# The last combine adds the residual by an identity product, and square and scaling read the accumulators tile by tile

## The edit

In `pe_last_tile` TensorE adds each 128 x 512 piece of `xres` to the scattered piece by a product of the f32 identity with it, accumulated in the same PSUM bank. The combine now goes token tile by token tile, 4 banks to a tile and two tiles in flight. `dve_last_combine` is gone; the square and the scaling read 1024 columns at a time out of PSUM. The gain row is loaded as one row and spread over the partitions by TensorE and copied by ScalarE, in place of a broadcasting DMA. All four down products of the last expert come ahead of the combine. `w_down` is laid out so that each half of a slab is contiguous in a partition.

```diff
--- before.py
+++ after.py
@@ -176 @@
 def buffers(nc, es, t):
     arena = es.enter_context(nc.sbuf_tensor("arena", [P, ARENA_BYTES // 4], F32))
-    banks = [es.enter_context(nc.psum_tensor("pb%d" % i, [P, 512], F32)) for i in range(8)]
-    t.bk = [b[:, :] for b in banks]
-    t.bkb = [b[:, :].bitcast(BF16) for b in banks]
+    t.pb = es.enter_context(nc.psum_tensor("pb", [P, 8 * 512], F32))[:, :]
+    t.bk = [t.pb[:, i * 512:(i + 1) * 512] for i in range(8)]
+    t.bkb = [b.bitcast(BF16) for b in t.bk]
     t.xres = Carver(arena, O_X, O_MIX).take(NT * D, F32).rearrange("p (i d) -> p i d", i=NT)
     a = Carver(arena, O_CONST, O_MISC)
@@ buffers
...
+    t.g3row = Carver(arena, O_FREE + 8192, O_CONST).take(D, F32)[0:1, :]
...
@@ -329 @@
     h.dma_start(out=t.g2b, in_=t.g2.partition_broadcast(P)).then_inc(s.d_g2, 16)
     h.wait_ge(s.gu, 4 * (NE - 1) + 1)
-    h.wait_ge(s.d_last, 16)
-    h.dma_start(out=t.g3b, in_=t.g3.partition_broadcast(P)).then_inc(s.d_g3, 16)
+    h.dma_start(out=t.g3row, in_=t.g3.rearrange("(o d) -> o d", o=1)).then_inc(s.d_g3, 16)
     for i in range(NT):
-        h.wait_ge(s.ob, i + 1)
+        h.wait_ge(s.ob, 2 * i + 2 if i < NT - 1 else 2 * i + 1)
         if i < NT - 1:
             h.dma_start(out=t.out[i * P:(i + 1) * P, :], in_=t.xres[:, i, :]).then_inc(s.d_o, 16)
         else:
             h.dma_start(out=t.out[i * P:(i + 1) * P, 0:1024], in_=t.xres[:, i, 0:1024]).then_inc(s.d_o, 16)
-            h.wait_ge(s.ob, i + 2)
+            h.wait_ge(s.ob, 2 * i + 2)
             h.dma_start(out=t.out[i * P:(i + 1) * P, 1024:D], in_=t.xres[:, i, 1024:D]).then_inc(s.d_o, 16)
     h.wait_ge(s.d_o, 16 * (NT + 1))
@@ -437 @@
     n = 6 * NE - 1
     slab_read(h, s, n - NRING)
-    for half, sem in ((0, s.d_ring[n % NRING]), (1, s.d_last)):
-        cols = slice(half * 512, half * 512 + 512)
-        h.dma_start(out=t.ring[n % NRING].rearrange("p (c n) -> p c n", c=KH)[:, :, cols],
-                    in_=t.w_down[NE - 1, 1].rearrange("p (c n) -> p c n", c=KH)[:, :, cols]).then_inc(sem, 16)
+    for q, sem in ((0, s.d_ring[n % NRING]), (1, s.d_last)):
+        cols = slice(q * 4096, (q + 1) * 4096)
+        h.dma_start(out=t.ring[n % NRING][:, cols], in_=t.w_down[NE - 1, 1, :, cols]).then_inc(sem, 16)
@@ -614 @@
 def pe_down(h, t, s, e, nb):
     dh, nn = nb // 2, nb % 2
     n = 6 * e + 4 + dh
-    w = t.ring[n % NRING].rearrange("p (c n) -> p c n", c=KH)
+    w = t.ring[n % NRING].rearrange("p (q c n) -> p q c n", q=2, c=KH)
     if e == NE - 1 and nb == 3:
         h.wait_ge(s.d_last, 16)
     else:
@@ -625 @@
     pe_rot_free(h, s, job)
     ins = None
     for c in range(KH):
-        ins = h.matmul(t.bk[4 + job % 2], lhsT=t.hidT[:, c, :], rhs=w[:, c, nn * 512:(nn + 1) * 512],
+        ins = h.matmul(t.bk[4 + job % 2], lhsT=t.hidT[:, c, :], rhs=w[:, nn, c, :],
                        start=(c == 0), stop=(c == KH - 1))
     ins.then_inc(s.dp, 1)
-def pe_last_combine(h, t, s, nb):
-
-    h.wait_ge(s.st, NE)
-    h.wait_ge(s.ylast, nb + 1)
-    for i in range(NT):
-        k = 8 * nb + i
-        if k >= 4:
-            h.wait_ge(s.xc, 32 * (NE - 1) + k - 3)
-        h.matmul(t.bk[k % 4], lhsT=t.ST[(NE - 1) % 2][:, i * P:(i + 1) * P], rhs=t.Yb[:, nb * 512:(nb + 1) * 512],
-                 start=True, stop=True).then_inc(s.cp, 1)
+def pe_last_tile(h, t, s, i):
+
+    if i == 1:
+        h.wait_ge(s.ylast, 4)
+    for nb in range(4):
+        if i == 0:
+            h.wait_ge(s.ylast, nb + 1)
+        if i >= 2 and nb % 2 == 0:
+            h.wait_ge(s.ob, 2 * (i - 2) + nb // 2 + 1)
+        bank = t.bk[4 * (i % 2) + nb]
+        cols = slice(nb * 512, (nb + 1) * 512)
+        h.matmul(bank, lhsT=t.ST[(NE - 1) % 2][:, i * P:(i + 1) * P], rhs=t.Yb[:, cols], start=True, stop=False)
+        ins = h.matmul(bank, lhsT=t.ident_f, rhs=t.xres[:, i, cols], start=False, stop=True)
+        if nb % 2 == 1:
+            ins.then_inc(s.cpl, 1)
 def pe_program(h, t, s):
@@ -752 @@
             pe_gather(h, t, s, e + 1, 2)
             pe_gather(h, t, s, e + 1, 3)
-    pe_down(h, t, s, NE - 1, 0)
-    pe_down(h, t, s, NE - 1, 1)
-    pe_last_combine(h, t, s, 0)
-    pe_down(h, t, s, NE - 1, 2)
-    pe_last_combine(h, t, s, 1)
-    pe_down(h, t, s, NE - 1, 3)
-    pe_last_combine(h, t, s, 2)
-    pe_last_combine(h, t, s, 3)
+    h.wait_ge(s.one, 2)
+    h.wait_ge(s.d_g3, 16)
+    for q in range(4):
+        h.matmul(t.bk[q], lhsT=t.one_row, rhs=t.g3row[:, q * 512:(q + 1) * 512], start=True, stop=True).then_inc(s.g3p, 1)
+    for nb in range(4):
+        pe_down(h, t, s, NE - 1, nb)
+    h.wait_ge(s.st, NE)
+    h.wait_ge(s.xc, 32 * (NE - 1))
+    h.wait_ge(s.g3a, 4)
+    for i in range(NT):
+        pe_last_tile(h, t, s, i)
@@ -881 @@
     h.activation(out=t.rs[:, 28:29], in_=t.ss[:, 28:29], func=AF.Sqrt, scale=1.0 / D, bias=EPS)
-    act_last_down(h, t, s, 0)
-    act_last_down(h, t, s, 1)
+    for q in range(4):
+        h.wait_ge(s.g3p, q + 1)
+        h.copy(out=t.g3b[:, q * 512:(q + 1) * 512], in_=t.bk[q]).then_inc(s.g3a, 1)
     for nb in range(4):
-        for i in range(NT):
-            k = 8 * nb + i
-            h.wait_ge(s.xc, 32 * (NE - 1) + k + 1)
-            if k >= 4:
-                h.wait_ge(s.sq3, k - 3)
-            h.activation(out=t.XeT[:, 4 * (k % 4):4 * (k % 4) + 4, :].rearrange("p k s -> p (k s)"),
-                         in_=t.xres[:, i, nb * 512:(nb + 1) * 512], func=AF.Square,
-                         accum_out=t.ss4[:, i, nb:nb + 1]).then_inc(s.sq3, 1)
-            if nb < 2 and i == 3:
-                act_last_down(h, t, s, nb + 2)
-            if nb == 3 and i >= 1:
+        act_last_down(h, t, s, nb)
+    for i in range(NT):
+        for hf in range(2):
+            k = 2 * i + hf
+            h.wait_ge(s.cpl, k + 1)
+            if k >= 2:
+                h.wait_ge(s.sq3, k - 1)
+            lo = 2048 * (i % 2) + 1024 * hf
+            h.activation(out=t.XeT[:, 8 * (k % 2):8 * (k % 2) + 8, :].rearrange("p k s -> p (k s)"),
+                         in_=t.pb[:, lo:lo + 1024], func=AF.Square,
+                         accum_out=t.ss4[:, i, hf:hf + 1]).then_inc(s.sq3, 1)
+            if hf == 0 and i >= 1:
                 act_final_root(h, t, s, i - 1)
     act_final_root(h, t, s, NT - 1)
@@ -1121 @@
                     scalar2=None, op0=ALU.mult).then_inc(s.y, 1)
-def dve_last_combine(h, t, s):
-    h.wait_ge(s.xc, 32 * (NE - 1))
-    for nb in range(4):
-        for i in range(NT):
-            k = 8 * nb + i
-            h.wait_ge(s.cp, 32 * (NE - 1) + k + 1)
-            x = t.xres[:, i, nb * 512:(nb + 1) * 512]
-            h.tensor_tensor(out=x, in0=t.bk[k % 4], in1=x, op=ALU.add).then_inc(s.xc, 1)
-
-
 def dve_final_sum(h, t, s, i):
-    h.wait_ge(s.sq3, 24 + i + 1)
-    h.reduce_sum(out=t.ss[:, 20 + i:21 + i], in_=t.ss4[:, i, :], axis=AX.X).then_inc(s.ssum3, 1)
+    h.wait_ge(s.sq3, 2 * i + 2)
+    h.reduce_sum(out=t.ss[:, 20 + i:21 + i], in_=t.ss4[:, i, 0:2], axis=AX.X).then_inc(s.ssum3, 1)
 def dve_program(h, t, s):
@@ -1195 @@
                             op=ALU.mult).then_inc(s.hid, 1)
         if e + 1 < NE:
             dve_select(h, t, s, e + 1)
+        else:
+            h.memset(t.one_row, 1.0).then_inc(s.one, 1)
         if e < NE - 1:
             for nb in range(4):
                 dve_down(h, t, s, e, nb)
-    dve_last_combine(h, t, s)
-
-
-    h.wait_ge(s.d_g3, 16)
-    dve_final_sum(h, t, s, 0)
+    h.wait_ge(s.g3a, 4)
     for i in range(NT):
-        if i + 1 < NT:
-            dve_final_sum(h, t, s, i + 1)
+        dve_final_sum(h, t, s, i)
         h.wait_ge(s.rs3, i + 1)
         h.reciprocal(out=t.rstd[:, 20 + i:21 + i], in_=t.rs[:, 20 + i:21 + i]).then_inc(s.rstd3, 1)
         h.wait_ge(s.rstd3, i + 1)
-        for cols in (slice(0, D),) if i < NT - 1 else (slice(0, 1024), slice(1024, D)):
-            h.scalar_tensor_tensor(out=t.xres[:, i, cols], in0=t.xres[:, i, cols], scalar=t.rstd[:, 20 + i:21 + i],
+        for hf in range(2):
+            cols = slice(1024 * hf, 1024 * hf + 1024)
+            lo = 2048 * (i % 2) + 1024 * hf
+            h.scalar_tensor_tensor(out=t.xres[:, i, cols], in0=t.pb[:, lo:lo + 1024], scalar=t.rstd[:, 20 + i:21 + i],
                                    in1=t.g3b[:, cols], op0=ALU.mult, op1=ALU.mult).then_inc(s.ob, 1)
@@ -1244 @@
     x = f(x)[0]
     by_k = lambda w: f(f(w)[0].reshape(NE, 2, 8, P, DE).transpose(0, 1, 3, 2, 4).reshape(NE, 2, P, 8192))
-    by_c = lambda w: f(f(w)[0].reshape(NE, KH, P, 2, 1024).transpose(0, 3, 2, 1, 4).reshape(NE, 2, P, 8192))
+    by_c = lambda w: f(f(w)[0].reshape(NE, KH, P, 2, 2, 512).transpose(0, 3, 2, 4, 1, 5).reshape(NE, 2, P, 8192))
     ident, iota, tri, ones = _consts()
     xpad = np.concatenate([np.zeros((HALO, D), np.float32), x], axis=0)
     pscale = f(f(pool_scale)[0].reshape(8, P).T)
```

(2 more changed lines are left out.)

## The computation

```python
def rmsnorm(x, g):
    xf = x.astype(jnp.float32)
    y = xf * lax.rsqrt(jnp.mean(xf * xf, axis=-1, keepdims=True) + EPS)
    return (y * g.astype(jnp.float32)).astype(x.dtype)

def expert_block(args):
    xb, e = args
    hid = jax.nn.silu(xb @ w_gate[e]) * (xb @ w_up[e])
    return hid @ w_down[e]

# 32 experts, two per token; x is (8192, 2048)
x = x + hierarchical_moe(h2, ...)        # weighted sum of the two experts' rows
return rmsnorm(x, norm_final_g)
```

## Where the time went without the edit

| | |
|---|---|
| median of three runs | 2799.8 us |
| lowest, highest | 2757.25, 2805.8 us |
| profiled execution: its time, its span | 2756.67 us, 2755.6 us |
| mean granted TensorE clock of its slowest core | 0.840 of full speed |
| PE busy | 2044.0 us (74%) |
| DVE busy | 1031.5 us (37%) |
| ACT busy | 314.0 us (11%) |
| DMA bytes, mean rate | 466.70 MB, 169 GB/s |
| chain of waits: PE, DVE, ACT | 61%, 18%, 2% |

### Its profile

One profiled execution on the slowest core, in us unless ns is written; L12 is line 12 of the kernel. 1 busy time (PEld: TensorE's weight loads), 2 busy tenths in 40 slices (PEclk: granted clock), 3 DMA queues, 4 the chain that ended last, 5 costly groups with the idle time before them and its releaser, 6 DMA issues.

```text
span 2755.6 us, 30741 instructions; the slowest of 8 cores (2743.9 to 2755.6 us)
## 1 busy us (share of the span) xinstructions
PE 2044.0 (74%) x11272; PEld 970.0 (35%) x11272; DVE 1031.5 (37%) x1485; ACT 314.0 (11%) x601; POOL 140.6 (5%) x269
## 2 busy tenths in 40 slices
PE   7989898777777776776776766777677677677674
PEld 3444444344333332332333333333333333333331
DVE  5433114434333333333333333333333333333336
ACT  4111222110000000000000000000000000000003
POOL 1111000000000000000000000000000000000000
PEclk9999999888888888888888888787888888888877
DMA  7999795999999999999999999999999999999996
GB/s 179 133 144 141 117 140 116 188 189 187 188 186 187 187 172 172 172 173 171 173 171 172 172 173 173 172 172 173 172 173 172 172 173 171 173 173 173 173 172 184
DMA packets 40432, 466.70 MB, mean 169 GB/s; under 512 B 5713, under 2 KB 8017, under 8 KB 12625
## 3 DMA queue, kind: packets, MB, share of 16 engines
q0 software_dynamic: 36368, 445.24, 95.2%
q1 hardware_dynamic: 3922, 19.52, 2.1%
HBM read 884.79 MB, written 25.17 MB: 330 GB/s over the span
## 4 chain that ended last, share of the span: by engine, by line
PE 61%; DVE 18%; issue 8%; another core or an unknown queue 7%; DMA 3%; ACT 2%; DVEq 1%; ACTq 0%; SPq 0%; POOLq 0%
PE pb L609 23%; DVE arena L1101 15%; PE pb L628 10%; PE pb L585 10%; PE pb L487 7%; PE pb L554 5%; PE pb L684 4%; DMA arena<-w_in 2%; DVE arena L1109 1%; ACT arena L805 1%; PE pb L743 1%; DVE arena L1194 1%; PE pb L565 1%; DVEq L1099 1%
## 5 line engine op out<-in xcount | busy, mean ns | idle before, releaser
L1101 DVE TENSOR_TENSOR arena<-pb,arena 128x512 f32<-128x512 f32 x992 | 647.4, 687 | 686.2 <-PE pb L554 649.0
L609 PE MATMUL pb<-arena 128*128 128x512 bf16 x2048 | 639.5, 482 | 92.0 <-DMA arena<-w_gate 75.1
L554 PE MATMUL pb<-arena 128*128 128x512 bf16 x992 | 416.4, 435 | 275.8 <-DVE arena L1101 272.7
L609 PEld LDWEIGHTS pb<-arena 128*128 128x128 bf16 x2048 | 242.7, 120 | 462.5 <-issue 344.3
L628 PE MATMUL pb<-arena 128*128 128x512 bf16 x1024 | 285.2, 441 | 132.4 <-DMA arena<-w_down 132.4
L1120 DVE TENSOR_SCALAR arena<-pb,arena 128x512 bf16<-128x512 f32 x124 | 93.1, 750 | 575.7 <-PE pb L628 575.7
L554 PEld LDWEIGHTS pb<-arena 128*128 128x128 bf16 x992 | 97.3, 98 | 578.0 <-issue 556.1
L585 PE MATMUL pb<-arena 128*128 128x128 bf16 x4096 | 284.9, 237 | 2.1 <-DVE arena L1109 2.1
L585 PEld LDWEIGHTS pb<-arena 128*128 128x128 bf16 x4096 | 276.5, 108 | 17.0 <-issue 2.2
L487 PE MATMUL pb<-arena 128*128 128x512 bf16 (+1 forms) x1408 | 240.2, 328 | 20.2 <-DMA arena<-w_in 17.0
L628 PEld LDWEIGHTS pb<-arena 128*128 128x128 bf16 x1024 | 110.1, 111 | 282.9 <-issue 208.6
(11 more groups left out here) (110 smaller groups left out, 683.5 us busy)
## 6 DMA issues: line engine op xcount, KB each, us to landing
arena<-w_up POOLq DMA_DIRECT2D x64, 2048.0 KB, 66.4
arena<-w_down POOLq DMA_DIRECT2D x63, 2048.0 KB, 66.7
arena<-w_gate POOLq DMA_DIRECT2D x56, 2048.0 KB, 66.5
arena<-w_in POOLq DMA_DIRECT2D x32, 512.0 KB, 20.9
early<-w_gate POOLq DMA_DIRECT2D x32, 512.0 KB, 25.8
arena<-early POOLq DMA_DIRECT2D x8, 2048.0 KB, 56.4
arena<-xh SPq DMA_DIRECT2D x8, 1024.0 KB, 17.7
arena<-w_out POOLq DMA_DIRECT2D x4, 2048.0 KB, 22.3
```

Source lines behind the costliest of these rows:

```text
L554: h.matmul(t.bk[4 + job % 2], lhsT=t.ST[eb][:, i * P:(i + 1) * P], rhs=t.Yb[:, nb * 512:(nb + 1) * 512], start=True, stop=True).then_inc(s ...
L609: ins = h.matmul(t.bk[b0 + nh], lhsT=t.XeT[:, kk, :], rhs=w[:, k8, nh * 512:(nh + 1) * 512], start=(kk == 0), stop=(kk == KD - 1))
L1101: h.tensor_tensor(out=x, in0=t.bk[4 + job % 2], in1=x, op=ALU.add).then_inc(s.xc, 1)
```

## Forecast, written ahead of the run

VectorE bound the old tail; in the new combine, products and late banks set the pace: start 2715.5, plus 42 us of tiles, plus 5 and 4, about 2766.5, 11 us more. On the 2799.8 median: 2811 us, range 2758 to 2832.

## On the chip

The kernel needs nearly the same time, 0.41% more.

The median of the changed kernel is 2798.21 us (2768.41 to 2825.33, six runs), that of the kernel before, with three more runs beside it, 2761.39 us (2757.25 to 2805.8, six runs). Two of the six runs before and three of the six after had a lower clock on one or both dies and are left out of the comparison; the others give a ratio of 1.0041, 95% interval 1.0021 to 1.0061, so 11 us slower (2768.41, 2771.12 and 2773.65 us against 2757.25, 2758.92, 2760.02 and 2762.76). The profiled execution took 2768.41 us, its span is 2767.4 us.

A forecast was written before the change was run, and what follows sets the result against it.

The forecast's parts named there:

- The pace of 5.5 us a tile: Combine, six later tiles: two pieces' products 2.25 us, square 1.2, root and reciprocal 0.7, half scaling 1.24, near 5.5 us.
- The first two tiles at 4.5 us: Combine's start: two tiles at TensorE's own cost, four pieces of 1.12 us each, 4.5 us a tile.
- 5 + 4 us behind the products: End of the tail: last square, root and two half scalings add 5 us, the last store 4.
- The combine's start: Before the first combine product: last half slab lands near 2713.6 us, eight down products bring the start to 2715.5.
- all 19.4 us of additions: VectorE in the tail: the change removes its 32 additions, which take 19.4 us.
- A warm start worth 2 us: Last expert's down products: starting them warm may return 2 us of the forecast loss.
- A half clock for the whole combine: Opposite danger, whole combine at half clock: 9 us a tile and about 2840 us; slower by over 2% got 0.03.
- an f32 product of one pass: Combine's f32 products at 0.45 us: pace 4 us a tile, stores end near 2748, time about 2792 us.

## Looking back

### Why the prediction failed on the time and held on the tail

**Main cause.** The change loses 11 us (ratio 1.0041) by two orders of work. One: ScalarE takes each token tile's root behind the next tile's first square, so the scaling that frees the tile's PSUM banks comes late, and six of eight tiles take 5.46 us where TensorE's products need 4.3. With the root moved up behind its own tile's second square, and nothing else, the stretch from the first combine product to the end falls from 50.9 to 42.2 us. Two: all four down products of the last expert stand ahead of the combine, so no combine work fills the wait for the last half slab. That order alone, put into the kernel before, lengthens its tail, from the last expert's down transposes to the end, from 55.4 to 62.3 us. The gains do not cover both: from the first combine product to the end, the kernel with four downs first and the old combine takes 46.5 us, the one with the new combine and an early root 42.2, so the new combine itself is worth 4.3 us (a difference between two kernels that also differ in the gain load and the layout of `w_down`). The late root takes 8.7 back, the downs first 6.9, which sums to 11.3 of the 12.9 us by which the mean tail grew, from 55.4 to 68.3. The remaining 1.6 us were not traced; the wait before the combine alone differs by more between the cores of one execution (14.4 to 19.7 us).

**The forecast time.** It was 11 us on top of 2799.8 us, 2811 us. The difference was right: 11.3 us between the means of the runs compared (2759.7 and 2771.1 us). The base was the failed step. 2799.8 us was the median of three runs, 2757.25, 2799.8 and 2805.8, and six runs gave 2761.39; set against that, 2811 claims 1.8% slower where 0.41% was measured. The profiled execution lay beside it at 2756.67 us, and the sum had been made on its span: 2766.5 us was forecast there and 2767.4 measured. That these agree to 0.9 us is partly luck. From the landing of the last half slab to the end 52.9 us was forecast and 52.5 measured on that core, 53.6 on the mean of eight; the landing itself was taken as unchanged and came 1.2 us later. The range 2758 to 2832 held the median of 2798.21, but it would have held that of the kernel before, 2761.39, too.

**The pace of 5.5 us a tile.** Right in mechanism and size: 5.46. It came from walking through the root's place in ScalarE's program, with durations from the old rows (its terms add up to 5.4). The f32 product was put at 0.9 us by halving 1.79, taken where neighbouring products ran at the half clock; it took 0.86.

**The first two tiles at 4.5 us, and 5 + 4 us behind the products.** The tiles took 4.3 each, and from the end of the products to the end of the core passed 8.7 us.

**The combine's start.** Forecast as the landing of the last half slab plus 1.9 us of products. It held in kind, but the lag was 2.0 us only on the three cores where TensorE had waited for the slab 1.1 us or less, and 2.5 to 3.5 us on the five where it had waited 2.3 us or more and the granted clock was 0.50 in part of the last down product or all of it. The prediction did not name the loss of overlap as a loss; it was inside its sum. Its own account of what the change removes (all 19.4 us of additions) therefore reads too well: the first of them had run inside the wait for the slab.

**A warm start worth 2 us.** Wrong. The four products that spread the gain over the partitions, ahead of the down products, were hoped to keep the clock up for them. They began at the full clock, but on the slowest core the granted clock fell to 0.50 at 2705.7 us, in their fourth (4.54 us for the four), and stayed there for the first 5 us of the down products. Besides, the landing sets the combine's start, so hardly anything could be won there: with the gain products taken away the stretch from the landing to the end was the same, 53.5 us against 53.6.

**A half clock for the whole combine, or an f32 product of one pass.** Neither came: the granted clock was 1.00 from 2717 to 2759 us, and a product has two records of 0.43 us. The price of the one-pass case was also summed wrongly. With 0.45 us less for each of the two products in a turn, 5.5 us becomes 4.6, not 4; and even at 4 us a tile the products end at 2747.5 us, the stores 9 us behind them at 2756.5 and not at 2748, which gives 2801 us and not 2792.

Open: the layout of `w_down` and of the last two half loads was not tried alone. On the slowest core the last half landed 61.4 us after its issue against 63.9 before, but over the eight cores it was 63.9 on the mean against 63.0 before (61 to 65 in both), so no gain of it shows. Nor was the old order of the down products put back into the changed kernel: its 6.9 us were measured in the kernel before.

### What to carry to other kernels

Where tiles cycle through a few PSUM banks, write down what must happen from a bank's last product to its release, in the program order of each engine: a cheap operation (a root of 0.19 us) behind a long one that waits for the next tile costs a part of that wait every turn, here 1.2 us. A reordering that lets a stage start later has to be charged with what used to run inside the wait before it. Put a forecast difference on the same execution from which it was summed, not on the median of three runs that lie 49 us apart.

### What the runs showed of the hardware

The f32 product of 128 x 512 with a 128 x 128 f32 matrix takes 0.86 us at full clock, against 0.215 for bf16, so four times as long; its two weight loads take 0.19 us each, a bf16 load 0.097, and hide behind the products. The Trainium skill, page "FP8 and Floating Point Precision", section "TensorE Precision Notes", gives true FP32 four passes through the array, and the trace agrees. On the loads the Trainium skill, page "TensorE: Matmul & The Clock Gate", section "Weight-path perf modes — Fast Weight Load (FWL) and DoubleRow", says that the fast weight load is not used for FP32 and was measured at about twice the speed. The factor of two between the loads here agrees with that, though no run separates it from the doubled width of the weights.

Unexpected was that with the long products the clock also stayed up. Windows of the kernel after, slowest core (the last columns are the granted clock, the DMA share and GB/s):

```profile
2717.00:2727.00 10.00, 8.98 (x27) 3.96 (x26) 2.12 (x4) 5.24 (x10) 0.00 (x0) 1.00 0.00 0
2727.00:2737.00 10.00, 8.54 (x24) 3.30 (x22) 4.47 (x8) 3.83 (x9) 0.00 (x0) 1.00 0.51 211
```

With the f32 products the granted clock was 1.00 in the whole loop. With them left out it fell to 0.50 (1.2 GHz) about two tiles into the loop and stayed there: a tile that had taken 3.75 us took 4.16, and the stretch from the first combine product to the end came to 38.7 us where 34 had been counted at the full clock. Some 2 of these 4.7 us are the clock's. The Trainium skill, page "TensorE: Matmul & The Clock Gate", section "What's actually happening", says that an idle array falls back to 1.2 GHz; here it was not idle but worked in bursts of 1.0 us with gaps of 0.2 to 2.3 us, and was held at 1.2 GHz all the same.
